# Gated DeltaNet scan: the 64-wide products of neighbouring chunks in one interleaved group, gate panels issued in two halves

### Which function is being tuned?

```python
def _gated_delta_rule(q, k, v, g, beta, state):
    ...
    a = jnp.where(strict, jnp.einsum('nbhid,nbhjd->nbhij', kb, kc) * decay, 0.0)
    ...
    sol = lax.linalg.triangular_solve(a + eye, rhs, left_side=True, lower=True, unit_diagonal=True)
    u, w = sol[..., :DV], sol[..., DV:]
    ...
    def step(S, inp):
        q_i, k_i, u_i, w_i, qk_i, g_i = inp
        v_new = u_i - jnp.einsum('bhck,bhkv->bhcv', w_i, S)
        ...
        S = (S * jnp.exp(g_last)[..., None, None]
             + jnp.einsum('bhck,bhcv->bhkv', k_i * jnp.exp(g_last[..., None] - g_i)[..., None], v_new))
        return S, o_i
...
gate = jax.nn.sigmoid(gates.reshape(Bsz, L, N_BRANCH, D_MODEL))
```

### Which lines change?

`y6` of chunk t and `w6` of chunk t-1 become one step `yw`, whose products alternate head by head; the two read different row halves and write different column halves of the array, and different PSUM banks. One gate panel a chunk is split: its first four blocks stand between `yw` and `un`, its last four after `x5` of the next chunk. `y5` and `x5` run one chunk ahead. The copy that ends `w6` goes from VectorE to ScalarE, and the multiplication of `S` by its decay moves ahead of the `kd` copy on VectorE. The last gate panel now stands ahead of `o`, not behind `sp` of the last chunk.

```diff
-    s += [("y5", 0)]
+    s += [("y5", 0)] + g() + [("x5", 0)] + g()
     for t in range(NT + 1):
-        now, before = t < NT, t > 0
-        s += [("ks", t - 1)] * before + (g() if t == 0 else []) + [("x5", t)] * now + g() + [("un", t - 1)] * before + (g() if t == NT else [])
-        s += [("kd", t), ("y6", t)] * now + [("o",)] * (t == NT) + [("sp", t - 1)] * before + [("w6", t)] * now + [("y5", t + 1)] * (t < NT - 1)
+        now, before, more = t < NT, t > 0, t < NT - 1
+        panel = next(take)
+        s += [("ks", t - 1)] * before + [("yw", t)] + ([("half", *panel[1:])] if now else [panel])
+        s += [("un", t - 1)] * before + [("kd", t)] * now + [("y5", t + 1)] * more + (g() + [("o",)] if t == NT else [])
+        s += [("sp", t - 1)] * before + ([("x5", t + 1)] * more + [panel] if before else [panel, ("x5", 1)]) * now
...
+    w5_turn = lambda t: max(2 * t, 1)
+    w6_turn = lambda t: min(2 * t + 3, 2 * NT)
...
-            elif kind == "gate":
+            elif kind in ("gate", "half"):
                 m, n = arg
-                if n == 0:
+                done = KT // 2 if kind == "gate" and ("half", m, n) in halves else 0
+                if n == 0 and not done:
                     claim_unit(("gate", m))
-                a = first[step]
+                a = first["gate", m, n]
                 landed(a)
-                tile(a, range(KT), psum[:, bank_of(("gate", m)), R * n:R * n + R], own).then_inc(sem["panel"], 1)
+                mm = tile(a, range(done, KT if kind == "gate" else KT // 2), psum[:, bank_of(("gate", m)), R * n:R * n + R], own, done, KT)
+                if kind == "gate":
+                    mm.then_inc(sem["panel"], 1)
...
-            elif kind == "y6":
+            elif kind == "yw":
 
                 t = arg[0]
-                pe.wait_ge(sem["xf_ok"], t + 1)
-                claim(3, "y_cp", 2 * t + 2)
+                if t < NT:
+                    pe.wait_ge(sem["xf_ok"], t + 1)
+                    claim(3, "y_cp", 2 * t + 2)
+                if t > 0:
+                    pe.wait_ge(sem["y_cp"], 2 * t)
+                    pe.wait_ge(sem["w_ok"], w5_turn(t - 1))
+                    claim(5, "w_ok", w6_turn(t - 1))
                 for h in range(BH):
-                    mm = pe.matmul(psum[HI, 3, 64 * h:64 * h + 64], at[LO, t, h, HI], xf[LO, t, h, LO], start=True, stop=True)
-                mm.then_inc(sem["y_mm"], 1)
-            elif kind == "w6":
-                t = arg[0]
-                pe.wait_ge(sem["y_cp"], 2 * t + 2)
-                pe.wait_ge(sem["w_ok"], 2 * t + 1)
-                claim(5, "w_ok", 2 * t + 2)
-                for h in range(BH):
-                    mm = pe.matmul(psum[LO, 5, 64 * h:64 * h + 64], y6s[HI, h], wT[HI, t, h, HI], start=True, stop=True)
-                mm.then_inc(sem["w6_mm"], 1)
+                    if t < NT:
+                        y = pe.matmul(psum[HI, 3, 64 * h:64 * h + 64], at[LO, t, h, HI], xf[LO, t, h, LO], start=True, stop=True)
+                        if h == BH - 1:
+                            y.then_inc(sem["y_mm"], 1)
+                    if t > 0:
+                        w = pe.matmul(psum[LO, 5, 64 * h:64 * h + 64], y6s[HI, h], wT[HI, t - 1, h, HI], start=True, stop=True)
+                        if h == BH - 1:
+                            w.then_inc(sem["w6_mm"], 1)
...
+        def lower_left():
+
+            if arg[0] > 0:
+                wait("w6_mm", arg[0])
+                fn(ACT.Copy, wT[LO, arg[0] - 1, :, HI], heads(psum[LO, 5, 0:256], 64), "w_ok", scale=-1.0)
...
-            elif kind == "w6":
-                t = arg[0]
-                wait("w6_mm", t + 1)
-                to(TS(wT[LO, t, :, HI], heads(psum[LO, 5, 0:256], 64), -1.0, None, ALU.mult), "w_ok")
...
-            elif kind == "sp":
+            elif kind == "un" and arg[0] < NT - 1 or step == ("sp", NT - 1):
                 t = arg[0]
...
                 own(TT(S[:], S[:], column(egl, t), ALU.mult))
```

More of the change, by code:

```diff
@@ L567, in _ @@
         own = lambda k: hlast[:, k, HALO + P:]
+        halves = {step for step in steps if step[0] == "half"}
         rows3 = lambda n, w=R: [slice(w * i, w * i + w) for i in range(n)]
@@ L874, in _ @@
                 mm.then_inc(sem["x5_mm"], 1)
-                claim(5, "w_ok", 2 * t + 1)
+                claim(5, "w_ok", w5_turn(t))
                 for h in range(BH):
@@ L903, in _ @@
                 t = arg[0]
-                pe.wait_ge(sem["w_ok"], 2 * t + 2)
+                pe.wait_ge(sem["w_ok"], w6_turn(t))
                 if t > 0:
@@ L1250, in _ @@
                 fn(ACT.Sigmoid, gates[:, arg[0]], group(key, 3), unit_out(key)[0])
-            elif kind in ("y5", "y6"):
-                i = 2 * arg[0] + (kind == "y6")
+            elif kind == "y5" or kind == "yw" and arg[0] < NT:
+                i = 2 * arg[0] + (kind == "yw")
                 wait("y_mm", i + 1)
-                if kind == "y6":
+                if kind == "yw":
                     if arg[0] > 0:
@@ L1257, in _ @@
                     fn(ACT.Copy, flat(y6s[HI]), psum[HI, 3, 0:256], "y_cp")
+                    lower_left()
                 else:
@@ L1264, in _ @@
                     fn(ACT.Copy, flat(y5s), psum[:, 3, 0:P], "y_cp")
+            elif step == ("yw", NT):
+                lower_left()
             elif kind == "un":
@@ L1698, in _ @@
                 own(TT(S[:], S[:], column(egl, t), ALU.mult))
+                if t == NT - 1:
+                    wait("sp_mm", NT)
+                    to(TT(S[:], S[:], heads(psum[:, 7, :]), ALU.add), "s_ok")
+            elif kind == "sp":
+                t = arg[0]
                 wait("sp_mm", t + 1)
```

### What did one profiled run look like?

How to read it: one execution, slowest core, us unless ns; L and a number is a source line. 1 busy time by engine, 2 the same in 40 slices (tenths; PEclk the granted TensorE clock), 3 DMA queues, 4 the chain that set the end, 5 groups by cost and what they waited for, 6 DMA issues and landing times.

```text
span 511.6 us, 9928 instructions; the slowest of 8 cores (505.2 to 511.6 us)
## 1 busy us (share of the span) xinstructions
PE 477.6 (93%) x4091; PEld 443.3 (87%) x4091; DVE 248.7 (49%) x551; ACT 162.4 (32%) x335; POOL 116.4 (23%) x163
## 2 busy tenths in 40 slices
PE   3967999999999997999899999999989999999995
PEld 3966999999999984568788999889989999999994
DVE  4776797878734996556132456523116111111002
ACT  5634565343575213436452211211022000000101
POOL 0863040655663940230000000003330000000001
PEclk9987999999999998899999999999999999999998
DMA  8981510004275762245555212238996888888881
GB/s 237 332 302 46 181 51 0 3 15 151 82 248 207 250 203 82 80 168 165 149 193 179 83 46 79 85 103 266 333 303 195 292 290 289 297 286 275 297 275 42
DMA packets 26476, 91.60 MB, mean 179 GB/s; under 512 B 3480, under 2 KB 4524, under 8 KB 25536
## 3 DMA queue, kind: packets, MB, share of 16 engines
q1 hardware_dynamic: 26432, 90.98, 54.2%
HBM read 88.61 MB, written 2.42 MB: 178 GB/s over the span
## 4 chain that ended last, share of the span: by engine, by line
PE 77%; DVE 14%; ACT 5%; issue 2%; DMA 1%; SPq 0%; DVEq 0%; ACTq 0%
PE psum L503 40%; PE psum L613 14%; PE psum L508 7%; PE psum L667 3%; DVE tmp L1481 2%; DVE tmp L1482 2%; ACT big L1006 2%; DVE z L1419 2%; DVE hpre L1390 1%; DMA kvw<-in_kvw 1%; ACT z L1006 1%; PE psum L886 1%; DVE dg L1375 1%; PE psum L894 1%; PE psum L540 1%
## 5 line engine op out<-in xcount | busy, mean ns | idle before, releaser
L503 PE MATMUL psum<-hlast,ring 128*128 128x132 f32 (+2 forms) x672 | 86.8, 287 | 0.0
L503 PEld LDWEIGHTS psum<-hlast,ring 128*128 128x128 f32 x672 | 82.0, 193 | 2.6 <-issue 0.9
L503 PE MATMUL psum<-vb,ring 128*128 128x132 f32 x672 | 75.9, 276 | 0.0
L503 PEld LDWEIGHTS psum<-vb,ring 128*128 128x128 f32 x672 | 75.8, 190 | 0.0
L1419 DVE SCALAR_TENSOR_TENSOR z<-psum,vec,z 128x256 f32<-128x256 f32 x96 | 46.5, 484 | 3.4
L1004 ACT ACT_TABLE_LOAD x25 | 32.1, 1283 | 27.4 <-DVE lnk L1427 8.2
L503 PE MATMUL psum<-at,ring 128*128 128x132 f32 x352 | 39.9, 276 | 0.0
L503 PEld LDWEIGHTS psum<-at,ring 128*128 128x128 f32 x352 | 39.8, 190 | 0.1
L613 PE MATMUL psum<-x_lo,w_hi 128*128 128x260 f32 (+1 forms) x272 | 37.8, 283 | 0.0
L1761 DVE TENSOR_TENSOR big<-psum,rb 128x264 f32<-128x264 f32 x22 | 9.4, 433 | 58.2 <-PE psum L503 56.9
L613 PEld LDWEIGHTS psum<-x_lo,w_hi 128*128 128x128 f32 x272 | 35.3, 189 | 0.4
(11 more groups left out here) (384 smaller groups left out, 800.5 us busy)
## 6 DMA issues: line engine op xcount, KB each, us to landing
ring<-in_wp SPq DMA_DIRECT2D x130, 512.0 KB, 4.7
at<-in_xt SPq DMA_DIRECT2D x7, 512.0 KB, 10.6
kvw<-in_kvw SPq DMA_DIRECT2D x3, 1024.0 KB, 14.2
ring<-in_wp SPq DMA_DIRECT2D x8, 384.0 KB, 5.2
hpre<-in_xw SPq DMA_DIRECT2D x2, 1040.0 KB, 15.2
hlast<-in_xw SPq DMA_DIRECT2D x1, 1056.0 KB, 7.3
hpre<-in_xw SPq DMA_DIRECT2D x2, 520.0 KB, 6.2
at<-in_memt SPq DMA_DIRECT2D x2, 512.0 KB, 4.4
```

The costliest lines, as they stand in the source:

```text
L503: mm = pe.matmul(out, ring[:, a % RING, P * b:P * b + P], rhs(k0 + i), start=(k0 + i == 0), stop=(k0 + i == last - 1))
```

### What were the times without the change?

| | |
|---|---|
| time, median of 3 | 513.96 us (512.73 to 515.13) |
| profiled execution, its time | 514.0 us |
| its span (slowest core) | 511.6 us; cores 505.2 to 511.6 |
| TensorE matmul busy | 477.6 us, 93% of the span |
| TensorE weight load busy | 443.3 us, 87% |
| VectorE / ScalarE / GpSimd busy | 49% / 32% / 23% |
| chain that ended last | PE 77%, DVE 14%, ACT 5%, issue 2%, DMA 1% |

### Did it help?

New time over old: 0.9932, so faster.

The changed kernel takes 511.05 us (median) where the kernel before takes 514.22 us; the ratio is 0.9932, 95% interval 0.9909 to 0.9955, so 3.5 us (2.3 to 4.7) are gained. Ratios and averages here leave out executions that ran well above the others of the same kernel, mostly with one die at a lower granted clock (one of the changed kernel's 20). The profiled execution took 513.0 us with a span of 510.8 us, set by two cores (510.8 and 510.5 us; the other six lie between 500.5 and 505.8), and the median core went from 508.4 to 504.6 us. Averaged over all eight cores, the span is 504.3 us in 19 executions of the changed kernel and 508.5 us in nine of the kernel before: 4.2 us less.

What follows compares the result with a forecast made beforehand. The prediction took the scan as bound by TensorE. Overlap of some 3.6 us plus 1.7 us at the edges, less 0.3 us for uncovered copies, gave 5 us: 508.9 us, range 506.5 to 512.0.

Steps and rivals of the forecast that it cites:

- Where the scan is bound: In the scan: TensorE is busy for 66.82 of 68.00 us, so what counts is whether the products get shorter.
- The size of the overlap: y6 and w6 interleaved: 0.60 to 0.74 us instead of 1.20, some 3.6 us in seven chunks.
- That the products must alternate to overlap: y6 and w6 in each chunk: alternating between separate blocks, 16 matmuls take at most 0.74 us instead of 1.20.
- The cover of ScalarE's copies: Before un: half a panel should just cover two ScalarE copies; 0.3 us taken off for what it does not.
- Half a panel: Half a gate panel ahead of un: taken as 1.0 us of the whole panel's 2.00.
- The edges: Start and end of the scan: two waits covered at the end, start waits cancelling; 1.7 us gained.
- The wait ahead of the normalization's product: End of the scan: the square, 0.60 us, some 1 us with what stands around it, falls behind the last sp.
- The wait for the update of S: After the last but one chunk: this wait of 0.70 us falls behind half a panel.
- At the start: Scan's start: one copy wait goes and another comes, between x5 and yw of chunk 1; counted as cancelling.

### Why was the prediction right in direction and range, and too large by 1.5 us?

The prediction said 508.9 us, 506.5 to 512.0, a gain of 5 us; measured are 511.05 us and a gain of 3.5 us (2.3 to 4.7). The main cause of the gain is the one it named: y6 of one chunk and w6 of the chunk before, 64-wide products on corners of the array that share neither rows nor columns, run at the same time. With their products alternating, the pair takes 0.61 us a chunk; with the two groups kept apart by half a gate panel, each takes 0.60 us. The scan's stretch, from y5 of chunk 0 to the end of the normalization's product, is 72.36 us in the kernel before, 68.44 with the change, and 73.02 with the change but the two groups apart: without the overlap nothing is gained.

- **Where the scan is bound, right.** TensorE was busy for nearly the whole stretch, so only shorter TensorE work could give much. Of the 3.92 us by which the stretch is shorter, 2.93 are busy time of TensorE (70.10 us before, 67.17 after) and 1.00 is idle time, which went at the edges.
- **The size of the overlap, right.** From 16 matmuls of y5 on two 32 by 32 corners in 0.37 us the prediction put the pair at 0.60 to 0.74 us; it took 0.61. Over seven chunks that is 4.1 us where 3.6 were counted. The Trainium skill, TensorEngine Tiling (Array Packing), section Key Properties, says that different tiles can load weights and multiply in parallel; the 0.61 us for a pair that took 1.20 us in turn agrees.
- **That the products must alternate to overlap, half right.** The prediction set alternating against "in turn" as if nothing else existed. With all of y6 ahead of all of w6, but next to each other, the pair took 0.89 us, and the stretch 70.16 us: 0.31 of the 0.59 us of overlap a chunk come from adjacency, 0.28 from alternating. What alternating gives is shown for the scan only: the whole time of that kernel was at 0.9934 of the kernel before, that of the change at 0.9932. The records show three matmuls of y6 starting behind the first of w6. The Trainium skill, TensorE: Matmul & The Clock Gate, Part 3 (Packing small matmuls), says that matmuls start and end strictly in program order; these starts (w6's first at 285.73 us, y6's sixth at 285.78) stand against it for two groups on different corners, though matmul ends are modelled in such records.
- **The cover of ScalarE's copies, mis-sized.** Half a panel was to cover the two copies that un (inverse times the corrected values) waits for, but for 0.3 us in all. It leaves 0.13 us in each of seven chunks, 0.9 us, because un's first weight load waits for the second copy and no longer runs ahead of the matmul. That the cover is needed at all is plain: with the panel whole and nothing there, un started 0.97 us after the pair, and the stretch took 74.49 us.
- **The edges, the step that failed.** For the start and the end of the scan 1.7 us were counted as gained; they came to about 0.6:
  - The wait ahead of the normalization's product went as forecast. The move of the last panel alone, made in the kernel before, shortened the stretch by 1.29 us.
  - The wait for the update of S (0.93 us by the chain) was counted as 0.70 gained, but w6 of the last chunk was hidden in it. That w6 now stands alone for 0.60 us, and the panel behind it takes 2.00 us instead of 1.80: 0.1 us are left.
  - The last but one sp (update of the state) waits 0.77 us for the copy of un, of which 0.44 are filled by the transposes of the keys: 0.3 us lost.
  - At the start, two waits of 0.80 us in all became one of 1.06 us, on VectorE's three copies after x5 of chunk 1, while the last 0.16 us of x5's products still run: 0.1 us lost, where the prediction let them cancel.
  - Half a panel was taken at half of 2.00 us, but takes 1.10 where it follows small products, so that a split panel costs 0.20 us more. There are eight of them; six times ks (keys times state), now behind a panel, gives 0.20 back: 0.4 us lost. The Trainium skill, TensorEngine Tiling (Array Packing), section Key Properties, says that changing the tiling mode drains TensorE; the 128 by 128 groups of ks are in line with that, at 0.89 us behind a panel and 1.10 us behind y5.

The sum by these terms is -4.1 + 0.9 - 0.6 = -3.8 us, where the stretch shows -3.9. That the overlap came out 0.5 us larger than counted and the cover 0.6 us worse cancelled by luck, so that the miss of the total is that of the edges. The whole kernel's 3.5 us (2.3 to 4.7) agrees with the stretch within its interval, and the average span of all eight cores fell by 4.2 us, from 508.5 to 504.3.

### What carries over to other kernels?

Where TensorE is full, look for groups of small products that use disjoint corners of the array and bring them side by side, from neighbouring iterations if need be; alternate them for the rest of the overlap (here 0.28 of 0.59 us a chunk). Price beside it every copy that the new neighbours put between products, and what each wait at the edges was hiding: a wait that goes away takes its cover with it, and work that ran inside it comes back onto the path. With a time that is the slowest of eight scattering cores, compare a stretch between two fixed instructions on each core: here it agreed within 0.03 us on the cores of one profile, while the counted times of the changed kernel went from 507.1 to 514.6 us. But look at the whole time as well: the 1.72 us that the scan lost without alternating showed there at most in part.

### What did the runs show of the hardware that was not expected?

Two groups of 64 by 64 products on different corners, in program order one behind the other, overlapped by 0.31 of 1.20 us without any interleaving, and their records start out of program order.

And the granted clock: before the change two of the eight cores needed 74.02 us for the scan's stretch instead of 72.36. On one of them, core 5, these are the 3.2 us with the two copy waits at the scan's start, and the gate panel behind them (length, then matmuls, weight loads, DVE, ACT, POOL, granted clock, DMA share, GB/s):
```profile
276.00:279.20 3.20, 2.36 (x59) 1.94 (x57) 1.21 (x3) 0.66 (x2) 0.00 (x0) 1.00 0.47 168
279.20:282.80 3.60, 3.60 (x19) 3.60 (x18) 0.75 (x3) 0.00 (x0) 0.00 (x0) 0.53 0.02 5
```
TensorE was busy for 2.36 of 3.20 us, and in the panel behind that the granted clock was 0.53, near the lower of its two levels (1.2 of 2.4 GHz), so that the panel took 3.60 us instead of 2.00. The same came in the scan of three of eight cores with only the last panel moved and of two with the panel whole, and on none of 32 cores in the four profiles of kernels with split panels. That does not show that the change saves these 1.66 us. In the kernel before, the two cores had a granted clock of 1.00 from 240 to 268 us, ahead of the scan, and again from 350 to 400 us, where the other six had 0.88 to 0.94 and 0.97: the fall stood at another place on these two, and was not one more. What decides on the place stays open.
